# One layer of a hybrid streaming encoder on 8 cores: output tables in two passes around a weight piece, remainders between copies of taps, angles later, one projection in another bank

**Trace summary.** One profiled execution on the slowest core, in us unless ns is written; L12 is line 12 of the kernel. 1 busy time (PEld: TensorE's weight loads), 2 busy tenths in 40 slices (PEclk: granted clock), 3 DMA queues, 4 the chain that ended last, 5 costly groups with the idle time before them and its releaser, 6 DMA issues. The chain is left out here.

```text
span 488.8 us, 5775 instructions; the slowest of 8 cores (483.2 to 488.8 us)
## 1 busy us (share of the span) xinstructions
PE 423.6 (87%) x2087; PEld 312.7 (64%) x2087; DVE 329.0 (67%) x485; ACT 232.6 (48%) x409; POOL 165.5 (34%) x167
## 2 busy tenths in 40 slices
PE   1999868888899999889998995689978997699994
PEld 1788756776788878767743472455556574388883
DVE  2725992687646789886778399688576945694332
ACT  4566419568565642422354331633531489951211
POOL 0004941522233443276728992046000015400000
PEclk9999989999899999999998999599998997798998
DMA  7988566998847522021029651035063227300141
GB/s 214 322 278 242 132 215 193 220 246 283 280 135 290 179 86 87 0 96 77 0 88 83 123 181 58 1 44 140 1 224 57 64 76 209 105 0 1 46 168 43
DMA packets 30867, 64.62 MB, mean 132 GB/s; under 512 B 14984, under 2 KB 16680, under 8 KB 29288
## 3 DMA queue, kind: packets, MB, share of 16 engines
q1 hardware_dynamic: 30840, 64.27, 45.4%
HBM read 58.20 MB, written 4.61 MB: 128 GB/s over the span
## 5 line engine op out<-in xcount | busy, mean ns | idle before, releaser
L869 PE MATMUL all_acc<-past_w_hi,past_x_hi 128*128 128x512 f32 x176 | 73.1, 415 | 17.3 <-DVE past_w_lo L717 10.1
L563 DVE TENSOR_TENSOR past_x_lo<-all_weights,past_x_hi 128x1024 fp32r<-128x1024 f32 x32 | 39.4, 1231 | 59.1 <-ACT past_x_hi L431 58.9
L869 PE MATMUL all_acc<-past_w_hi,past_x_lo 128*128 128x512 f32 x176 | 70.2, 399 | 0.0
L869 PE MATMUL all_acc<-past_w_lo,past_x_hi 128*128 128x512 f32 x176 | 70.0, 398 | 0.0
L431 ACT CAST past_x_hi<-all_weights 128x1024 fp32r<-128x1024 f32 x32 | 33.5, 1047 | 62.3 <-DMA all_weights<-in_x_t 33.5
L1159 PE MATMUL all_acc<-all_weights 128*128 128x512 f16 x264 | 60.5, 387 | 2.6 <-ACT past_q L1375 2.3
L869 PEld LDWEIGHTS all_acc<-past_w_hi,past_x_hi 128*128 128x128 f32 x176 | 34.0, 193 | 25.6 <-issue 10.1
L254 ACT ACTIVATE all_weights<-all_weights,all_gain_scaled 128x256 f16<-128x256 f32 x56 | 26.1, 504 | 46.8 <-DVE all_top L242 24.9
L1159 PEld LDWEIGHTS all_acc<-all_weights 128*128 128x128 f16 x264 | 25.8, 100 | 34.2 <-issue 5.9
L262 DVE SCALAR_TENSOR_TENSOR all_weights<-all_weights,all_gain_scaled 128x256 f16<-128x256 f32 x56 | 40.8, 776 | 8.5 <-ACT all_weights L254 8.4
L438 ACT ACTIVATE all_weights<-all_weights 128x1024 f32<-128x1024 f32 x32 | 33.7, 1055 | 11.8 <-DMA all_weights<-in_x_tok 11.1
(11 more groups left out here) (274 smaller groups left out, 902.6 us busy)
## 6 DMA issues: line engine op xcount, KB each, us to landing
all_weights<-in_x_t SPq DMA_DIRECT2D x32, 512.0 KB, 7.3
all_weights<-in_x_tok SPq DMA_DIRECT2D x32, 512.0 KB, 5.4
all_weights<-in_w SPq DMA_DIRECT2D x7, 1024.0 KB, 6.3
all_weights<-in_w_out SPq DMA_DIRECT2D x1, 2560.0 KB, 10.1
past_u<-in_w SPq DMA_DIRECT2D x4, 512.0 KB, 8.8
past_u<-rows SPq DMA_DIRECT2D x8, 256.0 KB, 10.3
own_cos<-in_x_tok SPq DMA_DIRECT2D x4, 512.0 KB, 6.6
out<-own_sin SPq DMA_DIRECT2D x8, 256.0 KB, 2.1
```

What stands on the lines that cost most here:

```text
L563: nc.vector.tensor_tensor(x_lo[:, t % 3], raw[t % 3], x_hi[:, t % 3], SUB).then_inc(lo_ready, 1)
L869: last = nc.tensor.matmul(acc[t % 3], x[:, t % 3, k, :], w[:, k, :], start=m == 0, stop=m == len(steps) - 1)
```

**Old kernel.**

| what | value |
|---|---|
| median of 3 runs | 494.81 us (494.06 to 498.58) |
| the profiled execution | 490.84 us, its slowest core's span 488.8 us |
| spans of the cores | 483.2 to 488.8 us, mean granted TensorE clock 0.935 to 0.957 |
| PE, DVE, ACT, POOL busy | 87%, 67%, 48%, 34% of the span |
| `mix_state` on TensorE | 271.26 to 275.07 us |
| remainders of piece 4 on VectorE | 278.53 to 288.18 us, 8 rows |
| projection 5 (v) / 6 (halo) on TensorE | 281.71 to 287.23 us / 287.07 to 289.40 us |
| remainders of piece 5 on VectorE | 308.25 to 312.32 us, 8 rows |
| copies of taps on VectorE | 312.24 to 321.74 us, 8 of 0.68 us (two recorded together) |
| first rounding of the angles on VectorE | from 322.98 us |

**Computes.**

```
z = rmsnorm(x) @ w_in                         # 1024 -> 2304: u, gate_ssm, q, k, v, gate_attn
# S5 branch: 32 groups x 16 channels, each drives a 64-dim complex diagonal state
s_t = A s_{t-1} + B u_t ;  y = Re(C s) + D u ;  y = gelu(y) ;  y = y * sigmoid(y @ glu_w + b)
y_ssm  = y * silu(gate_ssm)
# window attention: 8 q heads, 2 kv heads, own chunk of 64 and the chunk before, bias, sinks
y_attn = softmax(q k^T / 8 + bias, sink) v * silu(gate_attn)
out = rmsnorm(x + concat(y_ssm, y_attn) @ w_out)
```

**Modification.**

`output_powers` is parted into `output_product` (called twice) and `output_sum`. The first product stands ahead of piece 4 on VectorE, the second and the sum behind it. Piece 5 is only scaled ahead of the taps; its eight remainder rows stand one behind each copy of taps. GpSimd's first angle product waits for `ca_ready`. Projection 2 goes to a bank of `d_ps` and no longer waits for a move of `acc`. As `mix_state` writes `d_ps` too, it and the energy product of piece 4 change places: `mix_state` now stands behind projection 4.

```diff
# project(n), TensorE
-                    if n >= 2:
+                    if n >= 3:
                         pe.wait_ge(moved, n - 1)
-                    out = acc[:, n % 2, :]
+                    out = d_ps[:, 0, :] if n == 2 else acc[:, n % 2, :]
# TensorE's list
                 project(3)
+                self.spread_energy(pe, 4, top_ps)
+                project(4)
                 mix_state()
-                self.spread_energy(pe, 4, top_ps)
-                for n in range(4, 8):
+                for n in range(5, 8):
                     project(n)
# move(n), ScalarE
-                    unscale, frm = self.top[:, p, 4:5], acc[:, n % 2, :]
+                    unscale, frm = self.top[:, p, 4:5], d_ps[:, 0, :] if n == 2 else acc[:, n % 2, :]
# VectorE
-                def output_powers():
-                    ...
-                    tt(ca[:, :, :, :], ct, re, MUL)
-                    tt(c_im, cts, im, MUL)
+                def output_product(to, x):
+                    c_part = self.bc[:, 2 + x].unsqueeze(2).to_broadcast([P, GROUPS, STEP + 1, GROUP])
+                    power = pw[:, :, x, :].rearrange("p l g -> p g l").unsqueeze(3).to_broadcast([P, GROUPS, STEP + 1, GROUP])
+                    tt(to, c_part, power, MUL)
+
+                def output_sum():
                     nc.vector.tensor_tensor(ca[:, :, :, :], ca[:, :, :, :], c_im, ADD).then_inc(ca_ready, 1)
# move_taps, VectorE, behind each copy
                             "p (g x) -> p g x", x=P)).then_inc(taps_moved, 1)
+                        self.piece_lo_row(v, 5, n)
# VectorE's list
                 nc.vector.tensor_copy(line, y_ps[0:HEADS, 0, 0:LINE]).then_inc(line_ready, 1)
+                output_product(ca[:, :, :, :], 0)
                 prepare(4)
-                output_powers()
+                output_product(c_im, 1)
+                output_sum()
                 v.wait_ge(ca_ready, 1)
-                prepare(5)
+                self.scale_piece(v, 5, top_ps)
                 move_taps()
# GpSimd's list
                 nc.gpsimd.memset(toeplitz[:, :, :], 0.0).then_inc(tz_zeroed, 1)
+                g.wait_ge(ca_ready, 1)
                 nc.gpsimd.tensor_tensor(ang, over_k(s(f"hi{STEP}")), ks, MUL).then_inc(wound, 1)
```

More of the change, by code:

```diff
@@ L1533, in prepare @@
                     self.piece_lo(v, p)
-                def output_powers():
-                    ct, cts = (self.bc[:, n].unsqueeze(2).to_broadcast([P, GROUPS, STEP + 1, GROUP]) for n in (2, 3))
-                    re, im = (pw[:, :, x, :].rearrange("p l g -> p g l").unsqueeze(3).to_broadcast(
-                        [P, GROUPS, STEP + 1, GROUP]) for x in range(2))
-                    tt(ca[:, :, :, :], ct, re, MUL)
-                    tt(c_im, cts, im, MUL)
+                def output_product(to, x):
[3 more added lines that the diff above has]
+                def output_sum():
                     nc.vector.tensor_tensor(ca[:, :, :, :], ca[:, :, :, :], c_im, ADD).then_inc(ca_ready, 1)
```

**Predicted.** Chain of waits mostly on VectorE, TensorE binding the taps' start: they start near 307 us as before, end near 319 instead of 321.7; the gain of 2 to 3 us is kept, giving 492.3 us, range 487.5 to 497.5.

**After the run.** New time over old: 0.987, so faster.

The changed kernel takes 488.3 us (lowest 487.17) against 494.4 us of the kernel before (lowest 493.75). The ratio is 0.987, with a 95% interval of 0.985 to 0.990: 6 us less. The gain is well over the forecast one (492.3 us, 2.5 us less than before). The time lies inside the range, 0.8 us from its lower end, and in the band "faster by over 1%", which had been given a chance of 0.2.

A forecast was written before the change was run, and what follows sets the result against it.

The forecast's parts named there:

- `ca` ready about 7 us earlier, from a product in idle time and one without the angles beside it: VectorE around piece 4: both table products moved out of the way, `ca` ready near 299 instead of 306.4 us.
- the two terms named, 4.9 and 3.4 us: VectorE: first product fills idle 6.88 us (4.9 us); second takes 4.9 instead of 8.32 us without GpSimd's angles (3.4 us).
- GpSimd falls behind by about 5 us, at no cost: GpSimd, held up by the early product, falls about 5 us behind; its drive tables aren't wanted before the taps end.
- The taps do not start earlier, since TensorE binds: TensorE ahead of the taps: projections and `mix_state` end at 304.5 us at full clock; taps start near 307, as before.
- the released wait of projection 2: TensorE: projection 2 loses its 2.33 us wait, projection 3 ends near 268 us; projection 4 still waits for piece 4's energy.
- From the start of the taps to their last copy about 12 us (307 to 319): Taps stage: start near 307, end near 319 us; remainders and copies interleaved take about 10 us instead of 13.5.
- One remainder was to wait 3 us for the angles: VectorE among the copies of taps: one remainder row of piece 5 waits 3 us for GpSimd's angles, which now fall there.
- a copy with a row was put at 1.25 us: VectorE in the taps: copy and remainder row interleaved, eight times 0.68 + 0.5 us with gaps, about 10 us.
- What is gained is kept behind the taps: Behind the taps: the scan and all that follows keep the gain of 2 to 3 us.
- The rival (half clock for longer, slower by 3 us): TensorE at half clock into projection 5, losing 6 us or more: taps start at 311, 498 us; slower by over 1%: 0.14.

**Why the prediction was right in direction and short by more than half.**

**The main cause.** The kernel is 6.1 us faster (494.4 to 488.3 us) because the stretch from the first tap to the last copy of taps takes 9.0 us instead of 15.1. Two things make it. First, the eight remainder rows of piece 5 no longer stand between `ca` and the copies: put into the kernel before alone, that moves the last copy 4.2 us and the stage's end 4.9 us ahead. Second, TensorE comes to the taps without having stood still and runs them at full clock (1.00; before, six cores began them at 0.50 and two fell to it after some 4 us): with a filler (five products whose result nobody reads) added on TensorE to that kernel, the last copy is 6.3 us and the end 7.3 us ahead, all of the change's effect (6.2 and 6.8). With the rows ahead of the copies again, and all else of the change kept, the time was 1.000 of the kernel before.

The two parts add up either way round. Last copy of taps, us after the stage's start:

| | taps at half clock at first | taps at full clock |
|---|---|---|
| rows ahead of the copies | 63.8 (the kernel before) | 61.5 (with filler, the four cores that kept the clock) |
| rows between the copies | 59.6 (no filler) | 57.5 (with filler) |

The place of the rows is worth about 4 us, the clock about 2. The forecast had 2.5 us for the whole change and gave a chance of 0.2 to a gain of over 1%; that its range still held the time was owed to its width.

Step by step:

- *`ca` ready about 7 us earlier, from a product in idle time and one without the angles beside it.* Measured 6.0: the second product and the sum each waited about 1 us for GpSimd's late drive tables (5.81 and, on seven cores, 5.70 us, where the sum took 4.96 before). Right but for that; the two terms named, 4.9 and 3.4 us, add up to 8.3.
- *GpSimd falls behind by about 5 us, at no cost.* It fell behind by 14 us on seven cores (the clearing begins 43.6 us after the stage's start, 29.7 before) and by 9 us on the eighth, since the second product and the sum held it up too. That cost only the two waits of about 1 us, as the taps come late enough; it is what spoils them when they come earlier (below).
- *The taps do not start earlier, since TensorE binds.* Right: 48.7 us after the stage's start in both. The terms were right as well: TensorE stood still 7.88 us in front of the energy of piece 4 (8 forecast), and the projection behind it took 7.58 us instead of 5.34 at a granted clock of 0.50 (2 to 3 us forecast). From this it follows that the moved product cannot pay by itself, and with both products behind piece 4 again the stage's end was the same (220.5 against 220.9 us). That the released wait of projection 2 cannot pay by itself either is argued in the same way; it was not undone alone.
- *From the start of the taps to their last copy about 12 us (307 to 319).* This is the step that failed: 9.0 us. Two terms were mis-sized. One remainder was to wait 3 us for the angles; such a wait came (2.5 to 3.4 us on a scaling of 128x8 elements, for the angles on one core and for the clearing of `toeplitz` on seven), but ahead of the taps, while VectorE waited for TensorE anyway, and cost nothing. And a copy with a row was put at 1.25 us, where they follow each other every 0.99 us. That the taps themselves go from half to full clock was in the profile of before (granted clock 0.50 and 0.62 in the taps) and was entered as a cost of projection 4 only, not as a gain of the taps: 2.1 us at the last copy (59.6 us with the rows between the copies alone, 57.5 with TensorE kept at work as well).
- *What is gained is kept behind the taps.* 6.2 us at the last copy, 5.7 at the rounding, 5.1 at the tables, 5.7 at the end of the gate units on TensorE, 6.8 at the end. The dip at the rounding and the tables comes from the last row, which now stands behind the last copy, and from ScalarE's moves behind it, through which the chain of waits runs there. From the end of the gate units to the end of the kernel all cores of the changed kernel take 48.2 us, and those before 48.2 to 50.0, with a granted clock of 0.83 to 1.00 at 436 to 452 us. So about 1 us of the 6.8 does not come from the taps; why the clock dipped there before stays open.
- *The rival (half clock for longer, slower by 3 us)* did not come: the clock was at 0.50 in the first part of projection 4 and back at 1.00 by `mix_state`.

What the bank and the new place of `mix_state` do is double. Taken back together, they let the taps start 4.4 us earlier, but five of eight cores finished them 1.0 to 2.2 us later than the changed kernel, because GpSimd's clearing and angles then fell among the copies; on the other three the clearing held up nothing, and they finished 1.4 to 2.3 us earlier. So the two are no gain by themselves; they bring TensorE to the taps late, busy, and behind GpSimd's clearing.

**What to carry to other kernels.**

When TensorE and a copying engine pass small groups through two banks, nothing long should stand ahead of the first copy: here TensorE filled both banks, stood still, and on many cores came back at half clock. Long work of the copying engine that is not urgent is best cut and laid between the copies. When an idle gap of TensorE goes away or moves, count the clock of what stands behind the gap at both places, the old one as a gain and the new one as a cost; and read from the list of the other engines whether a slack can be used at all, since what was to fill it may wait for the very engine that is late. And look at every core: a median of 0.9 us was four cores with about 2 us and four with nothing.

**What the runs showed of the hardware.**

- GpSimd's operations held up even tiny ones of VectorE until they themselves ended: a scaling of 128x8 elements (0.23 us alone) took 3.75 us and ended within 0.02 us of a clearing on GpSimd, and a row of 128x256 (0.46 us) took 3.23 us beside the angles. Copies out of PSUM kept their 0.67 us in the same stretch.
- It works in both directions: a drive table operation of 128x512 (1.06 to 1.12 us) took 5.65 us on GpSimd beside VectorE's first product. The Trainium skill (SBUF — State Buffer, Who interferes with whom) says that whoever issues first gets the pair of ports that the two engines share "for the whole instruction", and that the other "fully blocks"; the numbers above agree.
- The clearing, which only writes, did not hold up a VectorE product with two inputs in SBUF: in the kernel before they ran together from 288.11 us and the product took 4.94 us. By the same section of the Trainium skill a VectorE instruction with two SBUF inputs contends with a GpSimd instruction that reads SBUF and not with one that only writes it; this trace agrees.
- With the filler in the kernel before, TensorE stood still behind the second group of taps for 2.12 to 2.93 us on four cores, and the granted clock stayed at 1.00; on the four others for 3.06 to 4.58 us, and it was at 0.50 in the taps behind it. With the old bank and the old place of `mix_state`, core 5 stood still for 1.73 us and, a group later, for 2.72 us, and was at 0.50 behind them. With the rows between the copies alone, taps began at 299.08 us behind 4.40 us of standing still and ran without a break; the clock was 0.50 at 301 to 304 us and 0.92 at 304 to 307.
